# Attention layer: 128-row output half-accumulations, output weights in two loads, last tile transposed on TensorE

## What was changed

The half-accumulations of the output projection take all 128 rows of a channel group in one matmul and alternate between two banks, so that VectorE adds one bank, not two, to the residual. The wait for the transposed attention half moves to the second half-accumulation. The row squares of a tile come one round earlier. The output weights come in two loads, the first earlier, and each residual row block has a semaphore of its own and is loaded two tiles ahead of the loop. For the last tile the first halves of the remaining four products come ahead of the attention half, GpSimd makes the head factors of the first two heads, and TensorE and ScalarE transpose the tile in the place of the DMA. The final row scaling stays on GpSimd for tiles 0 to 12; there the row factor comes ahead of the squares.

```diff
 # TensorE
-        def out_half(m):
-            k, t, hf = m // 2, m // 4, m // 2 % 2
-            if m == 0: pe.wait_ge(d_wout, 16) ...
-            if m % 4 == 0: pe.wait_ge(d_yt[t % 2], 16 * (t // 2 + 1))
-            if m % 2 == 0 and k > 0: pe.wait_ge(s_res, k)
-            for ft in range(4 * (m % 2), 4 * (m % 2) + 4):
-                for a in range(2):
-                    ins = pe.matmul(PS[:, 6 + a, :], lhsT=yT[64 * a:64 * a + 64, ft, t * 128:(t + 1) * 128],
-                                    rhs=wout[64 * a:64 * a + 64, ft, hf * 512:(hf + 1) * 512], ...)
+        def out_mms(k, q, bank):
+            t, hf = k // 2, k % 2
+            for ft in range(4 * q, 4 * q + 4):
+                ins = pe.matmul(PS[:, bank, :], lhsT=yT[:, ft, t * 128:(t + 1) * 128],
+                                rhs=wout[q][:, ft - 4 * q, hf * 512:(hf + 1) * 512], ...)
+            if q == 1: ins.then_inc(s_po, 1)
+        def out_half(m):
+            k, q, t = m // 2, m % 2, m // 4
+            if m < 2: pe.wait_ge(d_wout[q], 16) ...
+            if m % 4 == 1: pe.wait_ge(d_yt[t % 2], 16 * (t // 2 + 1))
+            if q == 0 and k >= 2: pe.wait_ge(s_res, k - 1)
+            out_mms(k, q, 6 + k % 2)
+        def transpose_last(p):
+            pe.wait_ge(s_res, 27 + p)
+            pe.wait_ge(s_n15, 2 * p + 2)
+            for i in range(2):
+                ins = pe.transpose(PBb[:, 2 + p, i * 128:(i + 1) * 128], yb[:, NT - 1, ...], identb[:])
+            ins.then_inc(s_tr, 1)
...
         for k in range(NK, 2 * NT):
-            out_group(k)
+            out_mms(k, 0, k - NK)
+        pe.wait_ge(d_yt[0], 16 * 8)
+        for k in range(NK, NK + 2): out_mms(k, 1, k - NK)
+        transpose_last(0)
+        transpose_last(1)
+        pe.wait_ge(s_tc, 2)
+        for k in range(NK + 2, NK + 4): out_mms(k, 1, k - NK)
 # ScalarE, behind the rounds (before: head_factor(0), fin(13), head_factor(1), fin(14), fin_last())
+        fin(13)
+        head_factor_last()          # Ln and Exp for heads 2 and 3 of the last tile
+        copy_last(0)                # transposed heads, PSUM -> yT
+        copy_last(1)
         fin(14)
         fin_last()
 # VectorE
         def residual(k):
-            if k < NK:
-                dve.tensor_tensor(out=part, in0=PS[:, 6, :], in1=part, op=ALU.add).then_inc(s_ra, 1)
-                dve.wait_ge(s_ra, k + 1)
-                dve.tensor_tensor(out=part, in0=PS[:, 7, :], in1=part, op=ALU.add).then_inc(s_res, 1)
...
+            acc = PS[:, 6 + k % 2, :] if k < NK else PS[:, k - NK, :]
+            dve.tensor_tensor(out=part, in0=acc, in1=part, op=ALU.add).then_inc(s_res, 1)
...
-            if b % 4 == 0 and b >= LAG + 4 and b < NR:
-                row_squares((b - LAG - 4) // 4)
+            if b % 4 == 3 and b >= LAG + 3 and b < NR - 1:
+                row_squares((b - LAG - 3) // 4)
             if b == NR - 1:
                 last_sum(0)
+                last_gate(0)        # waits for GpSimd's factors, not ScalarE's
         last_sum(1)
-        last_gate(0)
         last_gate(1)
 # GpSimd
+        pool.wait_ge(s_pj, 96 + NT)
+        pool.dma_start(out=wout[0][:], in_=w_out...[:, 0:4, :]).then_inc(d_wout[0], 16)
         pool.wait_ge(s_pw, 4)
-        pool.dma_start(out=wout[:], in_=w_out...).then_inc(d_wout, 16)
+        pool.dma_start(out=wout[1][:], in_=w_out...[:, 4:8, :]).then_inc(d_wout[1], 16)
...
         for t in range(NT - 1):
-            square(t)
             if t >= 2: row_factor(t - 2)
+            square(t)
             head_factor(t)
             gate(t)
             if t >= 2: final_norm(t - 2)
+        head_factor_last()          # heads 0 and 1 of the last tile
 # SyncE
-        for t in range(6): load_xr(t, d_xr)
+        load_xr(0)
+        load_xr(1)
...
         for t in range(NT - 1):
...
+            if NXR <= t + 2 < NT: sp.wait_ge(d_ot[t + 2 - NXR], 16)
+            if t + 2 < NT: load_xr(t + 2)
             sp.wait_ge(s_tail, t + 1)
             transpose_yb(t)
         store(12)
-        sp.wait_ge(s_n15, 4)
-        transpose_yb(NT - 1)
```

More of the change, by code:

```diff
@@ L116, in build @@
     yb, _ = sb("yb", [128, NT, 512], BF16, at=sga_at)
-    wout, _ = sb("wout", [128, 8, D], BF16, at=W_at + 8192)
+    wout = [sb("wout%d" % i, [128, 4, D], BF16, at=W_at + 8192 * i)[0] for i in range(2)]
     fgB, _ = sb("fgB", [128, D], F32, at=u2_at + 12288)
     junk5, _ = sb("junk5", [128, D], BF16, at=Z_at + 34880)
-    xr_at = ([Z_at + 4096 * i for i in range(4)] + [Wc_at, Wc_at + 4096, W_at, W_at + 4096]
+    xr_at = ([Z_at + 4096 * i for i in range(4)] + [Wc_at, Wc_at + 4096, W_at + 16384, W_at + 20480]
              + [u2_at + 4096 * i for i in range(3)])
@@ L130, in build @@
     sem = nc.alloc_semaphore
-    d_c0, d_const, d_cs, d_u, d_wpw, d_wout, d_fg = [
-        sem("d_" + n) for n in ("c0", "const", "cs", "u", "wpw", "wout", "fg")]
+    d_c0, d_const, d_cs, d_u, d_wpw, d_fg = [sem("d_" + n) for n in ("c0", "const", "cs", "u", "wpw", "fg")]
+    d_wout = [sem("d_wout%d" % i) for i in range(2)]
     d_x = [sem("d_x%d" % i) for i in range(NT)]
@@ L136, in build @@
     d_w = [sem("d_w%d" % i) for i in range(3)]
-    d_xr, d_o = sem("d_xr"), sem("d_out")
-    d_xq = [sem("d_xq%d" % i) for i in range(NT - NXR)]
+    d_o = sem("d_out")
+    d_xr = [sem("d_xr%d" % i) for i in range(NT)]
     d_ot = [sem("d_ot%d" % i) for i in range(NT - NXR)]
@@ L152, in build @@
         sem("dve_" + n) for n in ("halves", "addlow", "rowsq", "lasthead", "lastgate")]
-    s_a15 = sem("act_lasthead")
-    s_hg, s_frs, s_fin, s_pout = [sem("pool_" + n) for n in ("hgain", "frs", "fin", "out")]
+    s_a15, s_p15 = sem("act_lasthead"), sem("pool_lasthead")
+    s_tr, s_tc = sem("pe_lasttranspose"), sem("act_lastcopy")
+    s_hg, s_frs = [sem("pool_" + n) for n in ("hgain", "frs")]
+    s_fin = sem("dve_fin")
     s_mem, s_rs, s_add, s_cb, s_sq, s_hrs, s_tail = [
@@ L328, in values @@
             ins.then_inc(s_pv, 1)
+        def out_mms(k, q, bank):
+            t, hf = k // 2, k % 2
+            for ft in range(4 * q, 4 * q + 4):
+                ins = pe.matmul(PS[:, bank, :], lhsT=yT[:, ft, t * 128:(t + 1) * 128],
+                                rhs=wout[q][:, ft - 4 * q, hf * 512:(hf + 1) * 512], start=(ft == 0), stop=(ft == 7),
+                                skip_group_check=True)
+            if q == 1:
+                ins.then_inc(s_po, 1)
         def out_half(m):
-            k, t, hf = m // 2, m // 4, m // 2 % 2
-            if m == 0:
-                pe.wait_ge(d_wout, 16)
+            k, q, t = m // 2, m % 2, m // 4
+            if m < 2:
+                pe.wait_ge(d_wout[q], 16)
                 pe.wait_ge(s_ya, 16)
-            if m % 4 == 0:
+            if m % 4 == 1:
                 pe.wait_ge(d_yt[t % 2], 16 * (t // 2 + 1))
-            if m % 2 == 0 and k > 0:
-                pe.wait_ge(s_res, k)
-            for ft in range(4 * (m % 2), 4 * (m % 2) + 4):
-                for a in range(2):
-                    ins = pe.matmul(PS[:, 6 + a, :], lhsT=yT[64 * a:64 * a + 64, ft, t * 128:(t + 1) * 128],
[L342 to L354, removed]
+            if q == 0 and k >= 2:
+                pe.wait_ge(s_res, k - 1)
+            out_mms(k, q, 6 + k % 2)
[3 more added lines that the diff above has]
+            for i in range(2):
+                ins = pe.transpose(PBb[:, 2 + p, i * 128:(i + 1) * 128],
+                                   yb[:, NT - 1, (2 * p + i) * 128:(2 * p + i + 1) * 128], identb[:])
+            ins.then_inc(s_tr, 1)
         pe.wait_ge(d_y[0], 256)
@@ L375, in prog_pe @@
         for k in range(NK, 2 * NT):
-            out_group(k)
+            out_mms(k, 0, k - NK)
+        pe.wait_ge(d_yt[0], 16 * 8)
+        for k in range(NK, NK + 2):
+            out_mms(k, 1, k - NK)
+        transpose_last(0)
+        transpose_last(1)
+        pe.wait_ge(s_tc, 2)
+        for k in range(NK + 2, NK + 4):
+            out_mms(k, 1, k - NK)
     def prog_act():
@@ L437, in prog_act, with head_factor_last, copy_last @@
                            scale=0.125).then_inc(s_e, 1)
[L439 to L442, removed]
+        def head_factor_last():
+            act.wait_ge(s_l15, 4)
+            act.activation(out=small[:, LNA + 6:LNA + 8], in_=small[:, SSA + 6:SSA + 8], func=AF.Ln,
                            scale=1.0 / 128, bias=EPS).then_inc(s_a15, 1)
-            act.wait_ge(s_a15, 2 * p + 1)
-            act.activation(out=small[:, RSA + lo:RSA + lo + 2], in_=small[:, LNA + lo:LNA + lo + 2], func=AF.Exp,
+            act.wait_ge(s_a15, 1)
+            act.activation(out=small[:, RSA + 6:RSA + 8], in_=small[:, LNA + 6:LNA + 8], func=AF.Exp,
                            scale=-0.5).then_inc(s_a15, 1)
+        def copy_last(p):
+            act.wait_ge(s_tr, p + 1)
+            act.activation(out=yT[:, 4 + 2 * p:6 + 2 * p, (NT - 1) * 128:],
+                           in_=PBb[:, 2 + p, 0:256].rearrange("p (f i) -> p f i", f=2), func=AF.Copy).then_inc(s_tc, 1)
         def fin(t):
```

(65 more changed lines are left out.)

## The computation

```python
def reference(x, ...):                       # x (8, 2048, 1024) float32
    h = rmsnorm(x, norm_g)
    p = einsum("bsd,de->bse", h, w_in)       # 1024 -> 3584: a_val, a_glu, a_gate, q, k, v, b_gate
    y_a = conformer_conv_branch(a_val, a_glu, ...) * silu(a_gate)            # 512 channels
    w = softmax(q1 @ k1.T / 8) - lam * softmax(q2 @ k2.T / 8)                # 4 heads, q/k dim 64
    y_b = rmsnorm(w @ v, head_g) * (1 - lam_init) * silu(b_gate)             # value dim 128
    x = x + einsum("bse,ed->bsd", concatenate([y_a, y_b]), w_out)            # 1024 -> 1024
    return rmsnorm(x, final_norm_g)
```

## Baseline

| what | value |
|---|---|
| median of 3 runs | 595.37 us (595.23 to 596.18) |
| the profiled execution | 596.52 us; span of its slowest core 595.1 us |
| spans of the 8 cores | 583.4 to 595.1 us |
| TensorE matmul busy | 514.3 us (86%) |
| VectorE busy | 363.7 us (61%) |
| ScalarE busy | 338.5 us (57%) |
| GpSimd busy | 257.7 us (43%) |

### Its profile

One profiled execution on the slowest core, in us unless ns is written; L12 is line 12 of the kernel. 1 busy time (PEld: TensorE's weight loads), 2 busy tenths in 40 slices (PEclk: granted clock), 3 DMA queues, 4 the chain that ended last, 5 costly groups with the idle time before them and its releaser, 6 DMA issues.

```text
span 595.1 us, 20075 instructions; the slowest of 8 cores (583.4 to 595.1 us)
## 1 busy us (share of the span) xinstructions
PE 514.3 (86%) x8080; PEld 331.8 (56%) x8080; DVE 363.7 (61%) x619; ACT 338.5 (57%) x413; POOL 257.7 (43%) x227
## 2 busy tenths in 40 slices
PE   0799999999999999998578988987888888889864
PEld 0354444444444444444467776876777777778641
DVE  1576112444357883876235778777775787787794
ACT  2464211211100123972578989888887888898852
POOL 2232000066687883000012275667573766765650
PEclk9999999999999999999988999999998999999996
DMA  8967935230218374007930001223122111011113
GB/s 155 280 236 125 216 80 118 43 64 4 69 17 196 72 81 62 1 6 233 200 134 11 13 13 47 74 83 82 44 53 73 47 48 45 14 47 40 46 48 115
DMA packets 25082, 49.61 MB, mean 83 GB/s; under 512 B 11936, under 2 KB 16160, under 8 KB 23712
## 3 DMA queue, kind: packets, MB, share of 16 engines
q1 hardware_dynamic: 21440, 36.73, 21.1%
q0 software_dynamic: 3264, 11.54, 12.6%
q10 hardware_dynamic: 288, 0.07, 0.1%
HBM read 43.07 MB, written 8.39 MB: 86 GB/s over the span
## 4 chain that ended last, share of the span: by engine, by line
PE 58%; issue 13%; ACT 12%; DVE 12%; DMA 3%; DVEq 0%; ACTq 0%; POOL 0%; SPq 0%; POOLq 0%
PE PS L207 23%; ACT Eb L436 12%; PE PS L324 9%; PE PS L214 9%; PE PS L252 5%; PE PS L307 4%; DVE at_o L616 4%; DMA xf<-x 3%; PE PS L341 2%; PE PS L295 2%; DVE ob L597 2%; DVE ob L599 1%; PE PS L352 1%; DVE at_o L612 1%; PE PS L184 1%
## 5 line engine op out<-in xcount | busy, mean ns | idle before, releaser
L436 ACT ACTIVATE Eb<-PS 128x1024 bf16<-128x1024 f32 x256 | 246.8, 1024 | 58.3 <-PE PS L307 53.6
L324 PE MATMUL PS<-Vg,Eb 64*128 64x129 bf16 x4096 | 155.9, 221 | 22.6 <-DVE ob L599 18.4
L324 PEld LDWEIGHTS PS<-Vg,Eb 64*128 64x128 bf16 x4096 | 130.6, 96 | 26.2 <-issue 25.8
L207 PE MATMUL PS<-hT,wsl 128*128 128x512 bf16 x640 | 138.3, 379 | 0.0
L307 PE MATMUL PS<-QT,KT 64*128 64x128 bf16 x2048 | 106.6, 219 | 23.3 <-ACT Eb L436 15.9
L207 PEld LDWEIGHTS PS<-hT,wsl 128*128 128x128 bf16 x640 | 62.6, 98 | 75.5
L307 PEld LDWEIGHTS PS<-QT,KT 64*128 64x128 bf16 x2048 | 76.4, 95 | 45.3 <-issue 34.4
L597 DVE COPY ob<-PS 128x258 f32<-128x258 f32 x64 | 27.3, 427 | 70.6 <-PE PS L324 69.1
L214 PE MATMUL PS<-wsl,hT 128*128 128x512 bf16 x248 | 57.7, 386 | 4.8 <-DMA wsl<-w_in 2.9
L341 PE MATMUL PS<-wout,hT 64*128 64x512 bf16 x448 | 58.9, 376 | 1.8 <-issue 1.7
L773 POOL TENSOR_TENSOR at_t<-at_o 128x512 f32<-128x512 f32 x15 | 26.6, 1775 | 74.4 <-DVE at_o L616 74.4
(11 more groups left out here) (100 smaller groups left out, 597.3 us busy)
## 6 DMA issues: line engine op xcount, KB each, us to landing
xf<-x SPq DMA_DIRECT2D x16, 512.0 KB, 21.6
xr<-x SPq DMA_DIRECT2D x16, 512.0 KB, 8.6
out<-xr SPq DMA_DIRECT2D x15, 512.0 KB, 2.8
wsl<-w_in POOLq DMA_DIRECT2D x7, 1024.0 KB, 11.4
u<-uT SPq DMA_DIRECT2D x32, 64.0 KB, 4.1
QT<-yt SPq DMA_DIRECT2D x16, 128.0 KB, 5.8
KT<-yt SPq DMA_DIRECT2D x16, 128.0 KB, 2.3
wpw<-w_pw POOLq DMA_DIRECT2D x4, 512.0 KB, 7.2
```

What stands on the lines that cost most here:

```text
L207: ins = pe.matmul(PA[:, g % 4, :], lhsT=wsl[:, slot, dt, col * 128:(col + 1) * 128], rhs=hT[:, dt, tc * 512:(tc + 1) * 512], start=(dt == ...
L324: ins = pe.matmul(PS[:, 4 + a, j * 256:j * 256 + 129], lhsT=Eb[64 * a:64 * a + 64, c % NE, j, i * 128:(i + 1) * 128], rhs=Vg[64 * a:64 * a ...
L436: act.activation(out=Eb[:, c % NE, :, :], in_=PS[:, 2 * (c % 2):2 * (c % 2) + 2, :], func=AF.Exp, scale=0.125).then_inc(s_e, 1)
```

## Expected

From round 8 of attention on, ScalarE and TensorE were taken to share the bound. From 595.4 us, 11 us off the rounds' waits and 4.5 us off the tail gave about 580 us, range 571 to 589.

## Measured

The kernel now needs 1.1% more time.

The changed kernel takes 602.03 us (median of 4 runs, 601.09 to 603.81) against 595.3 us before on the same chip: 1.0114 times as long, 95% interval 1.0084 to 1.0144, or 6.7 us more. The span of the profiled execution is 601.7 us. Every median time of a kernel is over all its runs, while a ratio, and what is worked out from one in us, leaves out the runs in which the cores of one die were slower at a lower granted clock.

The account below looks back on a forecast made before the run.

Parts of the forecast that it names:

- The wait of 1.3 us once per tile: TensorE waiting for VectorE's addition of halves, 330 to 570 us; laid to the 1.22 us row squares behind the combination.
- about 4.5 us: Predicted length of the round of head scaling and combination, with the addition; still full, so some waits come back.
- 16.0 us by 12 waits: TensorE's total wait for VectorE's addition of halves between 330 and 570 us; most of it was expected to end.
- The pass would cost 1.22 us in the new round too: Row squares on VectorE, 1.22 us a pass, move one round earlier into a round that has no combination.
- 11 us off the rounds: Gain counted from ending most of TensorE's 16 us of waits for VectorE's addition of halves, 330 to 570 us.
- Halving the residual additions, 19 us of VectorE: Between 330 and 570 us, 27 residual additions of 0.69 us go, 19 us of VectorE.
- 4.5 us off the tail: Ahead of the last residual addition, DMA and earlier products save 5.5 us; transposes, copy and head factor return about 1.
- The rival, changeovers of 0.2 us each and 602 us: 56 half-accumulations, two 64/128-row changes each, add 22 us of TensorE, ending at 602 us; chance of slower by over 0.2%: 0.09.
- ScalarE needs at least 4.1 us a round: Floor for each round from round 8 of attention on: four exponentials of 1.02 us on ScalarE.

## Looking back

### Why the prediction was wrong

Forecast were 580 us, 15 us less than before; measured were 602.03 us, 6.7 us more. The main cause is the new place of the row squares on VectorE: in it each pass runs into GpSimd's final scaling and stands still until that ends, 3.17 us instead of 1.22. With the row squares alone put back the kernel took 594.24 us; its ratio to the kernel before is 0.9965, not 1.0114, which is 8.9 us. With GpSimd's scaling cut to 64 of 1024 columns the passes took 1.22 us in the new place too, and moving them made no difference (582.59 and 582.04 us).

- *The wait of 1.3 us once per tile was laid to the row squares behind the combination.* This step failed first. The kernel before has that wait behind another round, that of head scaling and combination, where VectorE's short operations stand beside GpSimd's gate and scaling; so does every one of TensorE's 72 waits for that addition between rounds 11 and 59, over all cores. The prediction put that round at about 4.5 us. It takes 5.71 us before and after, and 4.91 us with GpSimd's scaling cut to 64 columns. The row squares in their old place cost next to nothing: their round took 3.96 us, the plain ones 3.82 and 3.94. Dividing 16.0 us by 12 waits gave a size that fitted the pass, but the pass is not what stood ahead of the wait.
- *The pass would cost 1.22 us in the new round too.* This step made the loss. The prediction named GpSimd's scaling as something that "still runs beside" the rounds, but left out where in a tile that scaling lies: 404.0 to 409.4 us in the tile shown, across all of the new place, behind GpSimd's gate. The pass reads both inputs from SBUF; operations of VectorE with one operand in PSUM ran at their usual length beside the same GpSimd work. The Trainium skill, "SBUF — State Buffer", section "SBUF: two separate sides", states that a VectorE operation with two SBUF inputs and a GpSimd operation that reads SBUF take turns on a shared pair of ports, each holding it for its whole length. This pass agrees: it ended 1.1 us after GpSimd did. Two short operations with both inputs in SBUF agree only in part, and there the measurement decides: in the kernel before they took 2.18 us instead of 0.61 us beside GpSimd's gate and first scaling, but were done at 406.01 us, while that scaling ran to 407.61 us.
- *11 us off the rounds.* From round 11 to round 59 the cores needed 212.9 us before and 227.8 us after (medians), 14.9 us more. The passes lengthened their own round by 1.2 us, 14 us for twelve. But the round behind them was 0.3 us shorter than with them put back (3.81 instead of 4.15 us), and with the row squares alone put back rounds 11 to 59 still took 219.0 us: 8.8 of the 14.9 us went and 6.1 stayed. An estimate from the same traces gives about 5 of these to TensorE's changes between matmuls of 64 and of 128 rows: the two rounds of a tile that VectorE does not set took 4.18 and 4.15 us, not 3.94 and 3.96, so 0.43 x 12 = 5.2 us. The rest is open.
- *Halving the residual additions, 19 us of VectorE.* They went, but VectorE did not set the rounds from which they went. Put back, with the pairs of 64 rows, in the kernel that also has the row squares and the last tile's gate put back, they changed rounds 11 to 59 hardly at all (221.2 us, against 219.0 us with the row squares alone put back), though the whole kernel became 4.9 us slower than with one addition and 128 rows. Part of that is VectorE's copy for the last round, which came 4.71 instead of 3.38 us after the one before; the rest is open.
- *4.5 us off the tail.* From VectorE's copy for the last round to the end this held: 20.7 to 16.2 us. Overlooked was that the gate of the last tile's first two heads now waits on GpSimd ahead of that copy, with a factor that stands behind 5.2 us of scaling. With that gate alone put back the ratio to the kernel before is 1.0049, not 1.0114: 3.9 us (median 600.66 us).
- *The rival, changeovers of 0.2 us each and 602 us.* That it met the number was luck, as it is not the main cause. A changeover costs 0.11 us, not 0.2, and shows in two rounds of four, so about 5 us by the estimate above and not 22. The kernel with pairs of 64 rows was slower and not faster, but it also had the second additions and longer stops of TensorE, so it does not measure the changeovers by themselves.
- *ScalarE needs at least 4.1 us a round.* The floor was too high: 216 exponentials kept ScalarE busy for 208.4 us, 0.96 us each and 3.9 us a round. The sum did not use it.
- *Not foreseen:* attention starts better. Round 11 begins at 331.64 us instead of 337.55 (medians), and between 330.1 and 332.0 us in the other kernels with the new loads. Two stretches of 10 us, the kernel before and then the changed one (TensorE's busy time stands first; the last three columns are granted clock, share of the DMA engines, GB/s):

```profile
285.00:295.00 10.00, 5.92 (x177) 5.02 (x171) 3.05 (x9) 7.20 (x8) 0.00 (x0) 1.00 1.00 168
295.00:305.00 10.00, 5.68 (x122) 4.81 (x122) 1.83 (x5) 5.29 (x6) 0.00 (x0) 0.83 0.83 250
```

```profile
285.00:295.00 10.00, 5.74 (x139) 5.32 (x141) 1.93 (x7) 5.68 (x6) 0.00 (x0) 0.83 0.64 152
295.00:305.00 10.00, 8.10 (x252) 7.13 (x246) 4.18 (x13) 9.55 (x12) 1.03 (x1) 1.00 0.01 4
```

In these 20 us 4.2 MB still arrived before, and 1.6 MB, all but done by 295 us, in the changed kernel. In the kernel before, TensorE stopped at two places of its program here on all eight cores, for 1.6 to 3.8 and for 0.8 to 4.2 us, waiting for nothing that the profile shows; in the changed kernel it stopped at the first of them alone, for 1.5 to 3.5 us. From 280 to 335 us the granted clock stood at the lower of its two levels (1.2, not 2.4 GHz) for 10.2 us before and for 3.4 us in the changed kernel (medians over the cores). Ahead of round 8 the change touches only loads and the waits for them, so they are the likely cause; no run took them back alone.

The sum of what was measured: -5.9 at the start, +14.9 in rounds 11 to 59, +1.4 ahead of the last copy, -4.5 behind it, +5.9 us; the other 0.8 us lies between medians over the cores and the slowest core. With the row squares and the gate of the first two heads put back the change was a gain: 590.97 us, 0.9906 of before.

### What to carry to other kernels

Before moving an operation of VectorE, read in the timeline what GpSimd does at the new place, and whether the operation takes both inputs from SBUF; its length at the old place is not its price at the new one. Find the round behind which a wait stands by its row, not by a size that happens to fit. A small factor handed to another engine comes only after everything that stands ahead of it in that engine's order.

### What the runs showed of the hardware

VectorE's lengthening was not the same for each of its operations: row squares with both inputs in SBUF went from 1.22 to 3.17 us beside GpSimd's scaling, and additions with one input in PSUM stayed at 0.69 us. GpSimd's two scalings of 128x1024 took 2.88 us (by a factor per row) and 2.35 us (by a tensor). Between matmuls of 64 rows and of 128 rows TensorE lost about 0.11 us at each change. TensorE also stopped now and then, for up to 2.4 us in rounds 11 to 59 of the kernel before and of the changed one, in the middle of its matmuls, waiting for nothing that the profile shows, as here in the kernel before; in the 5 us that followed the granted clock was 0.66 (last column but two of the second line), that is 3.4 us of them at 1.2 and not 2.4 GHz. Six of the eight cores stopped at this same instruction of TensorE's program, for 0.6 to 2.0 us, so its place in the program has a part in it; why it stops stayed open.

```profile
454.88 1.15 PE L324 MATMUL PS<-Vg,Eb 64*128 64x129 bf16 x25 [2.01 <-issue]
455.00:460.00 5.00, 5.00 (x97) 4.58 (x94) 1.10 (x3) 2.92 (x3) 0.00 (x0) 0.66 0.02 3
```
